# The l2 norm of delta keys and queries done in the projection, and the places redrawn by which six streams are merged

## The edit

The l2 norm leaves `DeltaForm` and is done in `project_in`, once for each tile of keys and queries, before the tile is stored. After its convolution and SiLU, ScalarE squares the tile (the buffer of the raw tile takes the squares), TensorE sums them by head with `halves` (a long tile in four products of 512 columns, two behind piece c=0 and two behind piece c=1 of the row `root_row`; a short tile in one of 256 behind piece c=2), ScalarE takes Ln and Exp, VectorE multiplies (`normalise`), and the tile is stored. The row for that is three after a key tile's own and one after a query tile's own. `ROWS` is in another order, the steps of `between` move, one bank of four accumulators less is used in turn and a `spare` one takes sums. SiLU of value tiles is at fixed rows (`silu_row`).

In the mixer the squares, sums, roots and `kn` are gone, keys are turned and multiplied straight from the loaded tile, and the load has three slots (`KV_SLOTS`), freed by the products of keys. Nearly every place that a stream yields has another number, and the constants of `mix_tokens` too. Line numbers of the kernel after are 18 to 31 higher in the parts named here.

```diff
-    T_SM, T_DK, T_CF, T_CF + 1, T_DK + 1, T_CF + 2, T_CF + 3, T_DK + 2, T_DZ, T_DZ + 1, T_DV, T_DZ + 2, T_DV + 1, T_DQ,
-    T_DV + 2, T_DQ + 1, T_KC, T_DQ + 2, T_VC, T_NQ, T_KS, T_NQ + 1, T_VS, T_NQ + 2, T_KW, T_VW)]
+    T_SM, T_DK, T_CF, T_KS, T_DK + 1, T_CF + 1, T_VS, T_DK + 2, T_CF + 2, T_KC, T_DV, T_CF + 3, T_DQ, T_VC, T_DQ + 1, T_DV + 1,
+    T_DZ, T_DQ + 2, T_DV + 2, T_DZ + 1, T_DZ + 2, T_NQ, T_NQ + 1, T_NQ + 2, T_KW, T_VW)]
...
-        RAW, SPLIT, ACC = 2, 3, 5
+        RAW, SPLIT, ACC = 2, 3, 4
...
+        root_row = {row_of[t] + (3 if t in LONG else 1): t for t in NORMED}
+        silu_row = {13: T_DV, 18: T_DV + 1, 24: T_DV + 2}
...
+            def root_sums(tile):
+                buf, sums = conv_bufs(tile)
+                m, pieces = NORMED.index(tile), norm_pieces(tile)
+                act.activation(sums, buf, ACT.Square).then_inc(n_squared, 1)
+                act.preload_act_table_set(LOG_EXP)
+                for n, at, bank in pieces:
+                    act.wait_ge(n_summed, n + 1)
+                    act.activation(sums[:, at], bank, ACT.Ln, bias=eps[:, :]).then_inc(n_logged, 1)
+                act.wait_ge(n_logged, pieces[-1][0] + 1)
+                act.activation(sums, sums, ACT.Exp, scale=-0.5).then_inc(n_rooted, 1)
...
+                if r in root_row:
+                    silu(root_row[r])
+                    root_sums(root_row[r])
...
+            def normalise(tile):
+                buf, roots = conv_bufs(tile)
+                m = NORMED.index(tile)
+                dve.wait_ge(n_rooted, m + 1)
+                if tile in LONG:
+                    dve.tensor_tensor(buf, buf, roots, ALU.mult).then_inc(n_normed, 1)
+                else:
+                    dve.scalar_tensor_tensor(buf, buf, DH ** -0.5, roots, ALU.mult, ALU.mult).then_inc(n_normed, 1)
...
+            def sum_squares(tile, some):
+                _, squares_of = conv_bufs(tile)
+                pe.wait_ge(n_squared, NORMED.index(tile) + 1)
+                for n, at, bank in norm_pieces(tile)[some]:
+                    if n >= 2:
+                        pe.wait_ge(n_logged, n - 1)
...
+                    pe.matmul(bank, halves[:, :], squares_of[:, at], start=True, stop=True).then_inc(n_summed, 1)
...
+                    tile = root_row.get(r)
+                    if tile in LONG and c < 2:
+                        sum_squares(tile, slice(2 * c, 2 * c + 2))
+                    elif tile in NORMED and tile not in LONG and c == 2:
+                        sum_squares(tile, slice(0, 1))
...
-        if t >= 2:
-            sp.wait_ge(self.v.sem, self.v.after("kn", t - 2))
-            sp.wait_ge(self.pe.sem, self.pe.after("vt", t - 2))
+        if t >= self.KV_SLOTS:
+            sp.wait_ge(self.pe.sem, self.pe.after("kkB", t - self.KV_SLOTS))
...
-        pe.wait_ge(a.sem, a.after("sq", t))
-        for n, name in enumerate(("l2q", "l2k")):
-            if name == "l2k" or full:
-                self.bank.take(pe, name, t)
-                pe.matmul(self.bank.of(name, t)[:, 0:3 * P], sh.halves[:, :], self.sq[:, n, :], start=True, stop=True).then_inc(me.step(name), 1)
...
-        dve.tensor_tensor(self.kn[:, :, :], self.kv[:, b, 0:3, :], rs[1], ALU.mult).then_inc(me.step("kn"), 1)
...
-            yield 28 * j / n
+            yield 38.7 * j / n
...
     def sync(self, sp, t):
-        yield -8
+        yield -14.8
...
-        PACE, FORM_UNIT, APPLY_UNIT, CARRY_UNIT, NSA_AT, NSA_TO = 15, 1.4, 1.36, 0.9, 42, 340
+        PACE, FORM_UNIT, APPLY_UNIT, CARRY_UNIT, NSA_AT, NSA_TO = 15, 1.26, 1.49, 0.994, 42.7, 290
...
-            eng.wait_ge(shared.c_in, 16 * 3)
+            eng.wait_ge(shared.c_in, 16 * 2)
```

More of the change, by code:

```diff
@@ L224, in conv_count, with conv_done, conv_bufs, norm_pieces @@
             return (convolved.index(tile) + 1) * DN_TAPS
+        def conv_done(eng, tile):
+            if tile in NORMED:
+                eng.wait_ge(n_normed, NORMED.index(tile) + 1)
+            else:
+                eng.wait_ge(dn_step, conv_count(tile))
+        def conv_bufs(tile):
+            if tile in LONG:
+                return work[:, :], row[:, longs.index(tile) % 2, PAD:PAD + SEQ]
+            return own_work[:, conv_own.index(tile) % 2, :], own[:, shorts.index(tile) % 2, HIST:HIST + OWN]
+        def norm_pieces(tile):
+            first = sum(TB if t in LONG else 1 for t in NORMED[0:NORMED.index(tile)])
+            if tile in LONG:
+                return [(first + c, slice(c * NB, (c + 1) * NB), (spare, cf_bank)[c % 2][:, :]) for c in range(TB)]
+            return [(first, slice(0, OWN), spare[:, 0:OWN])]
         @block.sync
@@ L419, in cf_out @@
                                    bias=ln_b[:, c:c + 1]).then_inc(cf_done, 1)
-            between = {2: softplus, 7: decays, 11: cf_squares, 13: cf_root, 15: cf_out}
+            between = {2: softplus, 5: decays, 16: cf_squares, 18: cf_root, 19: cf_out}
+            silus = [rows[r] for r in range(NR) for rows in (silu_row, root_row) if r in rows]
             act.preload_act_table_set("sqrt_and_others")
@@ L437, in _ @@
                 split(r)
-            waiting = []
             for r, (tile, pieces) in enumerate(ROWS):
@@ L447, in _ @@
                     split(r + SPLIT)
-                if waiting and r - row_of[waiting[0]] >= 1:
-                    silu(waiting.pop(0))
-                if tile in convolved:
-                    waiting.append(tile)
-            for tile in waiting:
-                silu(tile)
             act.wait_ge(conv_sent, 16 * len(conv_long))
@@ L1049, in scalar @@
     def scalar(self, act, t):
-        me, pe, v, p, sh, b = self.a, self.pe, self.v, self.p, self.sh, t % 2
-        full = sh.full[t]
-        yield 0
-        act.wait_ge(self.kv_in[b], t // 2 * 16 + 16)
-        wait(act, v.sem, v.before("kn", t))
-        if full:
-            n = t - NT + OWN_TILES
-            act.wait_ge(self.q_in[n], 16)
-            act.activation(self.sq[:, 0, :], sh.qn[:, n, :, :].rearrange("p m t -> p (m t)"), ACT.Square)
-        act.activation(self.sq[:, 1, :], self.kv[:, b, 0:3, :].rearrange("p m t -> p (m t)"), ACT.Square).then_inc(me.step("sq"), 1)
-        for n, x in enumerate("qk"):
-            if x == "q" and not full:
-                continue
-            yield 1.5
-            act.wait_ge(pe.sem, pe.after("l2" + x, t))
-            act.activation(self.sq[:, n, :], self.bank.of("l2" + x, t)[:, 0:3 * P], ACT.Ln, bias=sh.eps[:, :]).then_inc(me.step("ln" + x), 1)
-            act.wait_ge(me.sem, me.after("ln" + x, t))
-            act.activation(self.sq[:, n, :], self.sq[:, n, :], ACT.Exp, scale=-0.5).then_inc(me.step("rs" + x), 1)
-        yield 4.5
+        me, v, b = self.a, self.v, t % 2
+        yield 0.642
         act.wait_ge(v.sem, v.after("diff", t))
```

264 lines of the change are left out of this document (134 added, 130 removed).

## What the kernel has to compute

```python
def l2norm(t):
    return t * lax.rsqrt(jnp.sum(t * t, axis=-1, keepdims=True) + EPS)
...
    qkv_c = jax.nn.silu(causal_depthwise_conv(qkv, conv_w))
    q, k, v = split_cols(qkv_c, ...)
    q = l2norm(heads(q, DN_DK)) * DN_DK ** -0.5
    k = l2norm(heads(k, DN_DK))
...
    # chunked_gated_delta, chunks of 64 tokens
    kk = jnp.einsum("bhnid,bhnjd->bhnij", k, k)
    a_mat = jnp.where(strict, kk * beta[..., :, None] * decay, 0.0) + jnp.eye(c)
    u = triangular_solve(a_mat, v * beta[..., None])
    w = triangular_solve(a_mat, k * (beta * jnp.exp(gam))[..., None])
    def step(state, inp):
        v_new = u_c - w_c @ state
        o_c = qd_c @ state + qk_c @ v_new
        state = state * gt_c + kd_c^T @ v_new
```

## Where the time went without the edit

| | us |
|---|---|
| median of 3 runs | 1085.11 |
| lowest, highest run | 1077.9, 1096.45 |
| profiled execution, its own time | 1081.9 |
| its span on the slowest core (5) | 1079.8 |
| spans of the 8 cores | 1055.8 to 1079.8 |
| busy on core 5: PE, DVE, ACT, POOL | 885.0, 538.3, 386.2, 226.5 |

### One profiled run, no edit

The page is one execution under the profiler, slowest core; times in us unless marked ns, Lnnn a source line. Parts: engine busy times, 40 slices in busy tenths (PEclk is TensorE's granted clock), DMA queues, the critical chain, the costliest instruction groups (busy, mean ns, idle before and its releaser), DMA issues. The chain is left out here.

```text
span 1079.8 us, 16714 instructions; the slowest of 8 cores (1055.8 to 1079.8 us)
## 1 busy us (share of the span) xinstructions
PE 885.0 (82%) x6768; PEld 743.4 (69%) x6768; DVE 538.3 (50%) x1102; ACT 386.2 (36%) x629; POOL 226.5 (21%) x153
## 2 busy tenths in 40 slices
PE   2889999999998274656688877898894769999996
PEld 2678888888887173533556755666684559999996
DVE  4556986561000153695484289577333465344422
ACT  6556242432211112424325233434341363343322
POOL 5124121221111100301000112210001032333441
PEclk9999999999999577877878586898995779999998
DMA  7323232323221796346515521522200966455521
GB/s 254 97 65 104 72 103 85 101 83 122 89 77 73 173 163 135 58 67 96 102 53 68 117 67 30 97 39 31 67 9 24 325 219 214 175 197 193 197 60 39
DMA packets 104636, 117.16 MB, mean 108 GB/s; under 512 B 56560, under 2 KB 88176, under 8 KB 100080
## 3 DMA queue, kind: packets, MB, share of 16 engines
q1 hardware_dynamic: 101536, 103.64, 36.7%
q10 hardware_dynamic: 3024, 12.45, 3.0%
HBM read 95.14 MB, written 20.94 MB: 107 GB/s over the span
## 5 line engine op out<-in xcount | busy, mean ns | idle before, releaser
L72 PE MATMUL proj_acc<-layer_h_hi,proj_w_hi 128*128 128x512 f32 (+2 forms) x456 | 167.2, 367 | 0.0
L73 PE MATMUL proj_acc<-layer_h_lo,proj_w_hi 128*128 128x512 f32 (+2 forms) x456 | 166.1, 364 | 0.0
L74 PE MATMUL proj_acc<-layer_h_hi,proj_w_lo 128*128 128x512 f32 (+2 forms) x456 | 166.0, 364 | 0.0
L278 POOL TENSOR_TENSOR proj_w_lo<-proj_w_raw,proj_w_hi 128x1024 fp32r<-128x1024 f32 x25 | 64.8, 2592 | 203.6 <-ACT proj_w_hi L296 203.5
L72 PE MATMUL out_bank<-out_h_hi,out_gu_hi 128*128 128x256 f32 x352 | 100.4, 285 | 3.7 <-POOL out_gu_lo L2141 3.7
L73 PE MATMUL out_bank<-out_h_lo,out_gu_hi 128*128 128x256 f32 x352 | 100.4, 285 | 0.0
L74 PE MATMUL out_bank<-out_h_hi,out_gu_lo 128*128 128x256 f32 x352 | 100.3, 285 | 0.0
L2136 POOL TENSOR_TENSOR out_w_lo<-out_w_raw,out_w_hi 128x1024 fp32r<-128x1024 f32 x22 | 73.8, 3359 | 110.9 <-ACT out_w_hi L2212 110.9
L74 PEld LDWEIGHTS proj_acc<-layer_h_hi,proj_w_lo 128*128 128x128 f32 x456 | 85.6, 188 | 13.2
L72 PEld LDWEIGHTS proj_acc<-layer_h_hi,proj_w_hi 128*128 128x128 f32 x456 | 85.7, 188 | 13.0
L73 PEld LDWEIGHTS proj_acc<-layer_h_lo,proj_w_hi 128*128 128x128 f32 x456 | 85.7, 188 | 12.8
(11 more groups left out here) (293 smaller groups left out, 1798.9 us busy)
## 6 DMA issues: line engine op xcount, KB each, us to landing
out_gu_raw<-in_w_gate_up SPq DMA_DIRECT2D x22, 1024.0 KB, 6.9
proj_w_raw<-in_w_in SPq DMA_DIRECT2D x26, 512.0 KB, 3.7
out_w_raw<-in_w_down SPq DMA_DIRECT2D x22, 512.0 KB, 4.5
turn_xt<-in_x SPq DMA_DIRECT2D x16, 512.0 KB, 4.4
proj<-proj_work ACTq DMA_DIRECT2D x6, 1024.0 KB, 4.9
form_kv<-proj SPq DMA_DIRECT2D x16, 384.0 KB, 6.1
form_bc<-rows SPq DMA_DIRECT2D x32, 192.0 KB, 6.7
proj<-proj_row ACTq DMA_DIRECT2D x4, 1024.0 KB, 4.0
```

What stands on the lines that cost most here:

```text
L72: pe.matmul(out, w_hi, a_hi, start=start, stop=False)
L73: pe.matmul(out, w_hi, a_lo, start=False, stop=False)
L74: return pe.matmul(out, w_lo, a_hi, start=False, stop=stop)
L278: pool.tensor_tensor(w_lo[:, r % SPLIT, :], w_raw[:, r % RAW, :], w_hi[:, r % SPLIT, :].bitcast(F32), ALU.subtract).then_inc(lo_done, 1)
```

## Measured

Change in run time: -2.6%.

The changed kernel is faster: median 1064.19 us of 4 runs against 1087.44 of 4 before, ratio 0.9735 with an interval of 0.9674 to 0.9796. Measured again later, the same kernel gave 0.970 (0.9648 to 0.9751). The profiled execution took 1052.19 us, its span is 1050.2 on core 2. Cores on a die that ran at a lower granted clock make some runs longer, whatever the kernel; the ratios leave those runs out.

A forecast was written before the change was run, and what follows sets the result against it. TensorE was taken to bound the projection and last stage, chains of waits the mixer, where no engine is full. From the profiled 1081.9 us, +31 in the projection and -45 in the mixer gave 1068 us, range 1034 to 1100.

The forecast's parts named there:

- The sums' work: Projection, TensorE: added sums of 512 columns for key tiles and 256 for query tiles, +12 us, bounds 11 to 14.
- The first sums' waits: Projection: TensorE reaches each long tile's first sums 1.4 us too early, three times, +4 us, bounds 0 and 8.
- The query tile's wait: Projection: TensorE waits for the first query tile's squares, behind VectorE's second conformer tile, +14.5 us, bounds 8 and 20.
- T: Projection: the moment row 10's tile is taken; the query tile's squares were forecast at T + 37.2, TensorE's arrival at T + 22.7.
- The projection: Whole projection stage: 12 + 4 + 14.5 + 0.5 = +31 us, bounds +18 and +42.
- Start and solves: Mixer: first key load to first solver read, -10 us (0 to -25); the four solves, -3 us (+8 to -20).
- The cross-check from PE's side: Mixer: 19.0 us of removed TensorE work and half of 57.5 us of waits make -48, beside the -45 forecast.
- The gaps: Mixer: three stretches between one group's solver stores and the next read, 96.0 to 81, -15 us, bounds 0 and -24.
- The tail: Mixer, last solver stores to next stage: NSA's pieces leave, 3.4 us a tile over five tiles, -17 us, bounds 0 and -25.
- (D): Mixer: slower, the read of AT holds SyncE's queue and gaps are no shorter; 1108 us, chance 0.13.
- (B): Projection: the first query tile's wait is covered, convolutions faster or VectorE ahead; 1053 us, chance 0.15.
- rival (A): Mixer: all waits for squares and keys go, TensorE's clock rises from 5 to 8 tenths towards 9; 1038 us, chance 0.20.

The follow-up runs named there:

- the first experiment: Changed kernel with every place and constant of the mixer's streams put back as before, norm still in the projection, three slots kept: ratio to before 1.0149, median 1097.41 us.

## Afterwards

### Why the prediction came out right, and which steps didn't

The time (1068 forecast, 1064 measured), the sign and both stages' directions came out as forecast. That the time came so near is partly luck. The forecast gain was 14 us from the profiled execution's 1081.9; that execution's counterpart took 1052.2, 30 us less, the medians differ by 23, and the ratio of 0.9735 is 29 us. Only half of the gain was forecast: the mixer gave 15 us more than its term, and the projection cost 4 us more than its own. Several steps failed.

- **The sums' work**, forecast 12 us: two products of 512 columns take 1.72 us and one of 256 takes 0.43, so 12 x 0.86 + 3 x 0.43 = 11.6. Right.
- **The first sums' waits**, forecast 1.4 each and 4 in all: 5.0 over three, longest 1.9. Right. The table's load takes 1.28 us at 118.45 and the Silu behind it starts at 119.75, so what the Trainium skill ("ScalarE: Activation LUTs", section "What ACT_TABLE_LOAD costs") adds as a drain, which would have made this term 8 us, does not show here.
- **The query tile's wait**, forecast 14.5 us: 11.7, with 2.5 behind it for the slow clock where 0.5 were allowed. The squares came at T + 34.4, not 37.2. Two durations were off and nearly cancelled: the convolution took 14.5 us, not 10.0, and the conformer tile 16.5, not 21.5. The rest is that the query tile's own passes took 1.9, not 2.8, and that the Silu's table was already loaded (at 259.64), so Silu and Square took 0.9, not 2.3.
- **The projection**, forecast +31, measured +35. The step that failed is that all of it was priced as the norm's, and the new order of tiles and the missing accumulator at nothing: the norm costs 25 and the others 10, as the norm left out shows. The norm's terms as found on TensorE, 11.6 + 5.0 + 11.7 + 2.5 = 30.8, include 6.5 us of waiting that stays without it.
- **Start and solves**, -10 and -3 forecast, -7 and -2 measured. With old places the same two stages were 8 and 10 us shorter, so that is what the removed sums and the third slot give; the new places give back part of it in the solves (195.0 against 187.1), probably since a third form and more of NSA lie there.
- **The cross-check from PE's side**, 19 us of work and half the waits, -48. It priced the removed sums, and the first experiment measured these at -19, the work alone: in sum nothing of the waits was gained. That it agreed with -45 was chance. Without new places the change is slower, 1.5%, which no rival said.
- **The gaps**, -15 forecast, -28 measured, and the reason was wrong. The prediction took the store of the third form for what had left them; that store is worth 4 us. The largest part that the runs found is the wait for the decays of the last form, whose load had moved ahead of the solver's stores: 15 us in the lists of the kernel before. The rest, some 9 us if the parts add up, stays open. The prediction looked only at stores and reads that wait, not at what a load behind them starts on other engines.
- **The tail**, -17 forecast, -24 measured: the reason was right, since NSA_TO alone sets it (63.9 to 85.9). The size was off: a tile took 8.65 us, near the 8.5 of the last step, not 10.2. The 3.4 us a tile that were forecast were 5.0. What NSA's pieces cost where they went depends on the other places: with NSA_TO alone changed, the stages ahead of the tail grew by 6 us in sum in the kernel before and by 2 in the first experiment's.
- **The rivals.** In (D) the read of AT holds SyncE's queue. The row is there, and it is large:

```profile
SPq L1276 <- PE mixer_bank L1291: 123.9, 14, 18.5
```

Almost none of it counts. In the first gap of core 2 the loads ahead were issued by 541.24 and the read at 542.32, so the store behind it (542.71) came 1.1 us late by it; in the three gaps together this wait is 5.0 us. Of the rest 107.6 lie in the solves, which are no longer for it (195.0 against 196.9), and 11.3 in the tail. (B), a covered query wait, did not come: it was 11.7 us. The clock of rival (A) rose only from 0.79 to 0.83.

### What to carry to other kernels

On an in-order queue a load is late for everything that the waiting engine has in its list, not only for its own consumer: follow a moved load to the instruction that waits for it, and read what stands behind that one. When a change moves work and redraws an order at once, price and run them apart: here the move with the old places lost 16 us, and two places of the old kernel were worth as much as the whole change. A check that sums different causes to the same number is no check.

### What the runs showed of the hardware that wasn't expected

VectorE's passes slow down beside GpSimd's. In the changed kernel's profile the first long tile's three passes, with GpSimd idle until the third, and the first value tile's, with three weight splits of GpSimd beside them:

```profile
95.59 7.12 DVE L534 SCALAR_TENSOR_TENSOR proj_work<-proj_row,proj_taps_dn,proj_work 128x2048 f32<-128x2048 f32 x3
```

```profile
251.16 1.29 DVE L531 TENSOR_SCALAR proj_work<-proj_row,proj_taps_dn 128x2048 f32<-128x2048 f32 x1 [6.59 <-ACT proj_row L340]
252.49 13.20 DVE L534 SCALAR_TENSOR_TENSOR proj_work<-proj_row,proj_taps_dn,proj_work 128x2048 f32<-128x2048 f32 x3
...
266.54 15.59 DVE L513 SCALAR_TENSOR_TENSOR proj_cf_conv<-proj_cf_val,proj_taps_cf,proj_cf_conv 128x256 f32<-128x256 f32 x30
...
282.43 1.52 DVE L534 SCALAR_TENSOR_TENSOR proj_own_work<-proj_own,proj_taps_dn,proj_own_work 128x256 f32<-128x256 f32 x3
```

```profile
100.72 4.25 POOL L300 TENSOR_TENSOR proj_w_lo<-proj_w_raw,proj_w_hi 128x1024 fp32r<-128x1024 f32 x1 [6.72 <-ACT proj_w_hi L318]
...
118.51 2.41 POOL L300 TENSOR_TENSOR proj_w_lo<-proj_w_raw,proj_w_hi 128x1024 fp32r<-128x1024 f32 x1 [13.55 <-ACT proj_w_hi L318]
...
252.16 2.56 POOL L300 TENSOR_TENSOR proj_w_lo<-proj_w_raw,proj_w_hi 128x1024 fp32r<-128x1024 f32 x1 [24.50 <-ACT proj_w_hi L318]
255.17 3.96 POOL L300 TENSOR_TENSOR proj_w_lo<-proj_w_raw,proj_w_hi 128x1024 fp32r<-128x1024 f32 x1 [0.45 <-ACT proj_w_hi L318]
259.70 3.83 POOL L300 TENSOR_TENSOR proj_w_lo<-proj_w_raw,proj_w_hi 128x1024 fp32r<-128x1024 f32 x1 [0.57 <-ACT proj_w_hi L318]
295.92 4.83 POOL L300 TENSOR_TENSOR proj_w_lo<-proj_w_raw,proj_w_hi 128x1024 fp32r<-128x1024 f32 x2 [32.39 <-ACT proj_w_hi L318]
```

Three passes take 7.12 us (2.4 each) where a split begins only in the third, and 13.20 beside three splits (4.4 each); the two other key tiles, beside two splits each, took 11.16 and 11.17. GpSimd's split takes 2.4 alone (at 118.51) and 3.8 to 4.0 beside VectorE in two of the three. The split that began at 100.72, in the middle of the first tile's third pass, took 4.25. The conformer's passes, after 266.5 with GpSimd idle, take 0.52 each; their mean over the profile before was 0.694. The sum of what both take alone is near what they take together: the tile's four passes alone are 1.3 + 7.1 us, the three splits 3 x 2.4, 15.6 in all, and all of them together end 14.5 us after the first pass began. The Trainium skill ("SBUF — State Buffer", section "Who interferes with whom") has VectorE and GpSimd hold one pair of ports in turn, one blocked by the other, and the trace agrees as far as the sum goes; the long split at 100.72 fits it too. A mean over a line hides two durations, and which one holds depends on what GpSimd does at that moment.
